# Reordered attention, shorter norms and block-by-block inner tiles in a two-layer encoder trunk on eight cores

### What is the reference?

```python
D_MODEL, D_FF, HG_HEADS, EPS = 1024, 4096, 8, 1e-6

def _rmsnorm(x, gain):
    y = x * lax.rsqrt(jnp.mean(x * x, axis=-1, keepdims=True) + EPS)
    return y * gain

def _hgrn2_mixer(h, w_in, w_out, g_norm, lb):
    ...                                     # o: (B, T, heads, 128) from the recurrence
    o = o * lax.rsqrt(jnp.mean(o * o, axis=-1, keepdims=True) + EPS) * g_norm
    o = o * jax.nn.silu(heads(zg))
    return o.reshape(B, T, HG_V_DIM) @ w_out

# layer 0, then the shared keys and values, then layer 1
x = x + g1 * _hgrn2_mixer(_modulate(_rmsnorm(x, norm_mix[0]), sh1, sc1), ...)
h = _modulate(_rmsnorm(x, norm_mlp[0]), sh2, sc2)
x = x + g2 * (jnp.square(jax.nn.relu(h @ mlp_w1[0])) @ mlp_w2[0])
k, v = jnp.split(_modulate(_rmsnorm(x, kv_norm), kv_shift, kv_scale) @ kv_w + kv_b, 2, axis=-1)
x = x + g1 * _swa_sink_mixer(_modulate(_rmsnorm(x, norm_mix[1]), ...), k_band, v_band, ...)
x = x + g2 * (jnp.square(jax.nn.relu(h @ mlp_w1[1])) @ mlp_w2[1])
return _rmsnorm(x, final_norm)
```

### What does the change do?

It has seven parts, each with its core of the diff.

1. Head norms: the norm factor is one Newton step from `rs`, an approximate reciprocal square root. Before, the refined factor was formed first and then multiplied by `gnorm` and by the gate. Now `o * gnorm * gate` is formed first, ScalarE squares `rs`, and the last steps and the split run on pairs of heads.

```diff
-                eng.activation(rsz_b[:, half], rs_b[:, half], ACT.Copy, scale=-0.5 / P).then_inc(rs_step, 1)
+                eng.activation(rsz_b[:, half], rs_b[:, half], ACT.Square).then_inc(rs_step, 1)
...
-                refine(banks2[3 - 3 * g][:, 0:4 * OWN], P, rs_b[:, half], rsz_b[:, half], rst_b[:, half],
-                       (rs_step, 3 * g + 2), rs_done, 3 * g, (rs_step, 3 * g + 3))
-                eng.scalar_tensor_tensor(out=o, in0=o, scalar=col("gnorm"), in1=rs_b[...], ...)
-                eng.tensor_tensor(o_b[:, m, :], o_b[:, m, :], qg[...], ALU.mult)
+                eng.scalar_tensor_tensor(out=o, in0=o, scalar=col("gnorm"), in1=gates,
+                                         op0=ALU.mult, op1=ALU.mult).then_inc(on_done, 1)
...
+                eng.scalar_tensor_tensor(out=o, in0=rs_b[:, half], scalar=-0.5 / P, in1=o,
+                                         op0=ALU.mult, op1=ALU.mult).then_inc(on_done, 1)
...
+                eng.scalar_tensor_tensor(out=rst_b[:, half], in0=banks2[3 - 3 * g][:, 0:4 * OWN], scalar=P * EPS,
+                                         in1=rsz_b[:, half], op0=ALU.add, op1=ALU.mult).then_inc(rs_done, 1)
...
+                for p in (2 * g, 2 * g + 1):
...
+                    eng.scalar_tensor_tensor(out=pair, in0=rst_b[:, at], scalar=3.0 * P, in1=pair,
+                                             op0=ALU.subtract, op1=ALU.mult).then_inc(og_done, 1)
```

```diff
-                both(i, y_b[:, d % 2, :])
-                eng.scalar_tensor_tensor(out=x[:, d, :], in0=y_b[:, d % 2, :], scalar=mod(gate, d), in1=x[:, d, :],
-                                         op0=ALU.mult, op1=ALU.add).then_inc(xs_done, 1)
+                eng.scalar_tensor_tensor(out=y_b[:, d % 2, :], in0=product_bank(i)[:, OWN:2 * OWN], scalar=mod(gate, d),
+                                         in1=x[:, d, :], op0=ALU.mult, op1=ALU.add).then_inc(pa_t, 1)
+                eng.wait_ge(pa_t, i + 1)
+                eng.scalar_tensor_tensor(out=x[:, d, :], in0=product_bank(i)[:, 0:OWN], scalar=mod(gate, d),
+                                         in1=y_b[:, d % 2, :], op0=ALU.mult, op1=ALU.add).then_inc(pa_free, 1)
```

```diff
-            for f in range(FF_TILES):
+            for k in range(STEPS):
+                for f in range(4):
+                    inner_tile(f, range(k, k + 1))
+            for f in range(4):
+                inner_tile(f, range(STEPS, KT))
+            for f in range(4, FF_TILES):
+                inner_tile(f)
```

```diff
-                partial(OWN_AT["kv"] + t)
+                eng.activation(t_b[:, t % 2, :], product_bank(i)[:, OWN:2 * OWN], ACT.Identity, bias=col("kvb", t))\
+                   .then_inc(pa_t, 1)
...
-                both(i, y_b[:, t % 2, :])
-                eng.wait_ge(pa_free, i + 1)
-                eng.tensor_scalar(dst, y_b[:, t % 2, :], col("kvb", t), None, ALU.add).then_inc(kv_done, 1)
+                both(OWN_AT["kv"] + t, kTa[:, t, :] if t < 2 else vTa[:, t - 2, :])
```

```diff
+            queries(0)
             eng.wait_ge(pa_free, OWN_AT["kv"] + 4)
-            queries(0)
-            eng.wait_ge(kv_done, 4)
```

```diff
 # ScalarE
             exps(1)
-            hi_upto(u0 + 3)
             queries(1)
             turned(0)
             queries_turned(1)
+            hi_upto(u0 + 3)
+            turned(1)
+            heads_hi(0)
+            exps(2)
             hi_upto(u0 + 4)
-            turned(1)
-            exps(2)
-            heads_hi(0)
             exps(3)
...
 # VectorE
             maxima(0)
-            lo_upto(u0)
             maxima(1)
             sums(0)
-            lo_upto(u0 + 1)
             sums(1)
             lo_upto(u0 + 3)
+            normalised(0)
             maxima(2)
-            normalised(0)
-            lo_upto(u0 + 4)
+            heads_lo(0)
             maxima(3)
             normalised(1)
-            heads_lo(0)
+            lo_upto(u0 + 4)
+            heads_lo(1)
             sums(2)
-            heads_lo(1)
             sums(3)
...
 # TensorE
             att_out(1)
             rows_turn(0)
-            rows_turn(1)
             mixed(0)
             mixed(1)
+            rows_turn(1)
```

```diff
-                    eng.tensor_tensor_reduce(out=xn1[:, half], in0=xt[:, half], in1=xt[:, half], ...)
...
+            def row_squares(r):
+
+                for c in range(2):
+                    half = slice(c * BANK, (c + 1) * BANK)
+                    eng.wait_ge(y_step, 4 * r + 2 * c + 2)
+                    eng.activation(xn1[:, half], xt[:, half], ACT.Square, accum_out=stat[:, r, c:c + 1]).then_inc(f_sum, 1)
+                    eng.wait_ge(f_sum, 4 * r + 2 * c + 1)
+                    eng.activation(stat[:, 4 + r, c:c + 1], stat[:, r, c:c + 1], ACT.Identity,
+                                   bias=stat[:, 4 + r, 0:1] if c else eps[:, :], scale=1.0 / D).then_inc(f_sum, 1)
...
+            row_squares(1)
             eng.wait_ge(y_step, 10)
-            second_half(1, y1)
+            second_half(1, y1, y1)
+            eng.wait_ge(f_part, 2)
+            eng.dma_start(out[:, BANK:D], y1[:, BANK:D]).then_inc(out_done, 16)
```

More of the change, by code:

```diff
@@ L141 @@
 Z1 = (6, 7, 2, 3)
+STEPS = 5
 def build(nc, xT, weights, ada, cbc_in, cols, consts_in, spans_in, masks_in, fin_in, out):
@@ L297, in build @@
         og_done, ohi_done, o_split = sem("og_done"), sem("ohi_done"), sem("o_split")
-        x_fin_in, xs_done = sem("x_fin_in"), sem("xs_done")
+        x_fin_in = sem("x_fin_in")
         nsq_done, nsum_ready, nms_done, nrb_done = (sem(n) for n in ("nsq_done", "nsum_ready", "nms_done", "nrb_done"))
@@ L302, in build @@
         r_done, rhi_done, hid_ready = sem("r_done"), sem("rhi_done"), sem("hid_ready")
-        kv_done, vt_ready, va_done = sem("kv_done"), sem("vt_ready"), sem("va_done")
+        vt_ready, va_done = sem("vt_ready"), sem("va_done")
         xt_ready, xt_done, diag_done, row_ready, row_done = (sem(n) for n in ("xt_ready", "xt_done", "diag_done", "row_ready", "row_done"))
@@ L392, in product_bank, with query_bank @@
             return bank[6 + i % 2] if i < 2 * HEADS else bank[2 + i % 4] if i < OWN_AT["w1"] else bank[i % 4]
+        def query_bank(gq):
+            return bank[1 if gq else 6]
         def score_bank(a, half):
@@ L509, in _ @@
                 unit(u)
[L510 to L513, removed]
+            eng.wait_ge(f_step, 2)
+            eng.dma_start(out[:, 0:BANK], y1[:, 0:BANK]).then_inc(out_done, 16)
             eng.wait_ge(out_done, 32)
@@ L787, in head_rms, with gated_hi @@
                 eng.wait_ge(rs_step, 3 * g + 2)
-                eng.activation(rsz_b[:, half], rs_b[:, half], ACT.Copy, scale=-0.5 / P).then_inc(rs_step, 1)
[L790 to L793, removed]
+                eng.activation(rsz_b[:, half], rs_b[:, half], ACT.Square).then_inc(rs_step, 1)
+            def gated_hi(p):
+                eng.wait_ge(og_done, p + 1)
+                eng.activation(o_hl[:, 2 * p:2 * p + 2, 0:OWN], o_b[:, 2 * p:2 * p + 2, :], ACT.Copy).then_inc(ohi_done, 1)
             eng.preload_act_table_set("natural_log_exp_and_others")
@@ L799, in _, with norm @@
             gated_hi(0)
+            gated_hi(1)
             head_rms(1)
-            gated_hi(1)
-            def norm(stage, before):
+            gated_hi(2)
+            gated_hi(3)
+            def norm(stage, part, splits):
                 for d in range(KT):
-                    before(d)
-                    eng.wait_ge(xs_done, KT * stage + d + 1)
+                    splits(d)
+                    eng.wait_ge(pa_free, OWN_AT[part] + d + 1)
                     eng.activation(sq[:, d, :], x[:, d, :], ACT.Square).then_inc(nsq_done, 1)
@@ L824, in modulate @@
                     eng.activation(hi_of(k), src(k), ACT.Identity, bias=mod(shift, k)).then_inc(nhi_done, 1)
[L826 to L831, removed]
+            norm(0, "out", lambda d: hi_upto(PARTS["out"] + d + SPLIT))
             modulate(0, SH2, lambda k: xn[:, k, :], lambda k: hl[:, k, 0:OWN])
@@ L843, in _ @@
                 eng.activation(hid[:, 2 * j:2 * j + 2, 0:OWN], r_b[:, :, :], ACT.Copy).then_inc(rhi_done, 1)
[L845 to L851, removed]
+            norm(1, "w2", lambda d: hi_upto(PARTS["w2"] + 4 * d + 3 + SPLIT))
             modulate(KT, KSH, lambda k: xn[:, k, :], lambda k: hl[:, k, 0:OWN])
@@ L856, in _ @@
             for t in range(4):
-                partial(OWN_AT["kv"] + t)
+                i = OWN_AT["kv"] + t
+                eng.wait_ge(pa_ready, i + 1)
+                wait(eng, pa_free, i - 1)
+                eng.activation(t_b[:, t % 2, :], product_bank(i)[:, OWN:2 * OWN], ACT.Identity, bias=col("kvb", t))\
+                   .then_inc(pa_t, 1)
                 hi_upto(PARTS["kv"] + t + SPLIT)
@@ L867, in queries @@
                 eng.wait_ge(q_ready, gq + 1)
-                eng.activation(q_b[:, gq * BANK:(gq + 1) * BANK], bank[gq], ACT.Copy).then_inc(q_out, 1)
+                eng.activation(q_b[:, gq * BANK:(gq + 1) * BANK], query_bank(gq), ACT.Copy).then_inc(q_out, 1)
```

(95 more changed lines are left out.)

### Where does the old version spend its time?

The page is one execution under the profiler, slowest core; times in us unless marked ns, Lnnn a source line. Parts: engine busy times, 40 slices in busy tenths (PEclk is TensorE's granted clock), DMA queues, the critical chain, the costliest instruction groups (busy, mean ns, idle before and its releaser), DMA issues.

```text
span 726.4 us, 9470 instructions; the slowest of 8 cores (714.1 to 726.4 us)
## 1 busy us (share of the span) xinstructions
PE 646.1 (89%) x3480; PEld 557.2 (77%) x3480; DVE 571.4 (79%) x885; ACT 386.0 (53%) x567; POOL 74.8 (10%) x124
## 2 busy tenths in 40 slices
PE   3588999999999879979787999999978898999995
PEld 1366777887788769868686999999977676788784
DVE  1788787869978736895677999989979766799795
ACT  4522673354510458521465666655556755788672
POOL 0001012213133200000030000011320000000000
PEclk9899999999999879999988999999998969799998
DMA  8996656989999695420143688899993983799920
GB/s 261 338 313 179 201 163 206 268 264 314 291 313 334 196 303 189 155 79 30 43 127 136 225 274 262 265 295 331 342 323 92 309 326 115 194 337 340 323 81 29
DMA packets 45630, 166.43 MB, mean 229 GB/s; under 512 B 4960, under 2 KB 5088, under 8 KB 45584
## 3 DMA queue, kind: packets, MB, share of 16 engines
q1 hardware_dynamic: 31424, 114.18, 47.8%
q0 software_dynamic: 14160, 51.65, 22.9%
HBM read 165.28 MB, written 0.52 MB: 228 GB/s over the span
## 4 chain that ended last, share of the span: by engine, by line
PE 38%; issue 27%; DVE 18%; DMA 11%; ACT 4%; SPq 1%; POOL 0%; POOLq 0%; ACTq 0%; DVEq 0%
PE bank L1470 38%; DMA raw<-in_weights 5%; DMA raw<-in_ada 4%; DVE ada_raw L974 3%; DMA ada_raw<-in_ada 3%; DVE w_lo L967 2%; DVE raw L974 2%; DVE x_all L1041 1%; DVE e_b L1149 1%; ACT h L606 1%; DVE h L1049 1%; DVE ada_h L974 1%; SPq L488 1%; DVE bank L1082 1%; ACT w_hi L576 1%
## 5 line engine op out<-in xcount | busy, mean ns | idle before, releaser
L967 DVE TENSOR_TENSOR w_lo<-raw,w_hi 128x1024 fp32r<-128x1024 f32 x176 | 212.4, 1228 | 30.6 <-ACT w_hi L576 28.8
L1470 PE MATMUL bank<-w_hi,h 128*128 128x512 f32 x640 | 207.8, 406 | 14.6 <-ACT h L606 12.7
L576 ACT ACTIVATE w_hi<-raw 128x1024 fp32r<-128x1024 f32 x176 | 184.3, 1057 | 60.9 <-PE bank L1470 37.0
L1470 PEld LDWEIGHTS bank<-w_hi,h 128*128 128x128 f32 x640 | 120.9, 192 | 47.0 <-ACT h L606 16.0
L1470 PE MATMUL bank<-w_lo,h 128*128 128x512 f32 x320 | 126.7, 399 | 0.0
L1470 PE MATMUL bank<-hl,w_hi 128*128 128x384 f32 x288 | 89.1, 380 | 6.5 <-DVE hl L1275 6.5
L974 DVE CUSTOM_DVE_ANT_0 ada_raw<-ada_raw,cact 128x1024 f32<-128x1024 f32 x62 | 75.0, 1234 | 13.6 <-DMA ada_raw<-in_ada 13.5
L1470 PE MATMUL bank<-hl,w_lo 128*128 128x192 f32 x288 | 74.4, 258 | 0.0
L1470 PE MATMUL bank<-hid,w_hi 128*128 128x384 f32 x256 | 74.3, 364 | 0.0
L1470 PEld LDWEIGHTS bank<-w_lo,h 128*128 128x128 f32 x320 | 61.9, 194 | 13.8
L1470 PE MATMUL bank<-hid,w_lo 128*128 128x192 f32 x256 | 64.4, 252 | 0.0
(11 more groups left out here) (237 smaller groups left out, 993.3 us busy)
## 6 DMA issues: line engine op xcount, KB each, us to landing
raw<-in_weights SPq DMA_DIRECT2D x176, 512.0 KB, 6.6
ada_raw<-in_ada POOLq DMA_DIRECT2D x59, 512.0 KB, 7.3
raw<-in_ada POOLq DMA_DIRECT2D x37, 512.0 KB, 7.4
x_all<-in_xT SPq DMA_DIRECT2D x8, 512.0 KB, 11.0
ada_h<-in_ada SPq DMA_DIRECT2D x8, 512.0 KB, 17.2
raw_h<-in_weights SPq DMA_DIRECT2D x1, 2560.0 KB, 13.0
ada_raw<-in_ada SPq DMA_DIRECT2D x3, 512.0 KB, 17.3
ada_raw<-in_weights SPq DMA_DIRECT2D x1, 1536.0 KB, 18.1
```

The lines of the kernel that those rows point to most:

```text
L576: eng.activation(w_hi[:, v % SPLIT, :], raw_place(v), ACT.Copy).then_inc(hi_done, 1)
L967: eng.tensor_tensor(w_lo[:, v % SPLIT, :], raw_place(v), w_hi[:, v % SPLIT, :].bitcast(f32), ALU.subtract).then_inc(lo_done, 1)
L1470: return eng.matmul(o, a, b, start=start, stop=stop, skip_group_check=loose)
```

### What were the times without the change?

| what | value |
|---|---|
| time, median of 3 runs (lowest to highest) | 728.57 us (726.05 to 739.21) |
| time of the profiled execution | 728.21 us |
| span of its slowest core (fastest core 714.1) | 726.4 us |
| TensorE busy | 646.1 us (89%) |
| TensorE weight load busy | 557.2 us (77%) |
| VectorE busy | 571.4 us (79%) |
| ScalarE busy | 386.0 us (53%) |
| GpSimd busy | 74.8 us (10%) |
| mean granted TensorE clock, slowest core | 0.943 of full |
| read from HBM | 165.28 MB, 228 GB/s over the span |

### Faster or slower?

The kernel now needs 2.7% less time.

The changed kernel is faster: the ratio to the kernel before is 0.9734, with a 95% interval of 0.9682 to 0.9785. On 728.57 us that is 19.4 us less (15.7 to 23.2), or about 709 us, where 716.5 was forecast. The plain median of its four executions is 713.57 us (706.81 to 719.6).

The account below looks back on a forecast made before the run. The prediction took TensorE to bound the kernel almost everywhere the change acts, with its waits at seams and the low clock behind them to gain. Terms summed to 15.2 us, less 3 for give-back: 716.5 us, range 710 to 722.

Parts of the forecast that it names:

- Head norms: Head norms: TensorE's 4.1 us wait falls to 0.7, 3.4 less, and most of the low clock around it goes, 2 us.
- The 3 us taken off: Whole kernel: 3 us subtracted from the 15.2 us sum for what VectorE, nearly full, and the weight stream give back.
- The attention order of layer 1: Layer 1's attention: about 2 us from the copy of the second queries, 2.4 from the clock, perhaps 0.5 from the rest.
- The new row squares: End of the kernel: the second half's product can follow the first addition at once, 1.3 us.
- Stream tiles and block-by-block tiles: Two norms: dropped copy shortens chains about 0.3 us each, and TensorE works while the norm's blocks arrive; 1.5 together.
- First queries: Layer 1's attention: the first queries no longer wait for the key and value tiles, 2.1 us.
- ScalarE's earlier copy of the second queries: Layer 1's attention: the copy no longer waits behind two splits, so about 2 of the 2.8 us wait go.
- the rest of the order: Layer 1's attention: the remaining changes of order give perhaps 0.5 us.
- The clock's term: Behind the second queries' copy: ten microseconds at clock 0.52 lose nearly 5 us; half counted, 2.4.
- the way to a slower kernel that the prediction feared: Output-weight and row-square splits come too late, weights are fetched late, TensorE starves at lower clock: about 733 us.

### Why was the prediction right and wrong?

The direction was right and most of the places too, but the size was not: 12 us less were forecast and the ratio of 0.9734 says 19.4 (the traces 18.4). Three steps failed. The 3 us taken off for what VectorE and the weight stream would give back were not given back. The attention order of layer 1 was put at 4.9 us and gave 6.7, as its part at full clock was put at 2.5 and measured 4.3. The new row squares were counted at one place, 1.3 us, and gave 1.6 us at each of two.

The main cause of the gain is that TensorE stands still for less time at the seams between products, and runs behind some of them at full clock where it ran at half. The largest such seam is layer 1's attention: from the second queries to the first output product it took 22.9 us before and 16.2 us after, and 22.8 us again with the old order of ScalarE, VectorE and TensorE put back there.

- **Head norms: nearly right.** Forecast were 3.4 us of wait and 2 of clock. The wait fell from 4.1 to 1.0 us, the clock in the ten microseconds around it rose from 0.72 to 1.00, and the stage got 4.8 us shorter; with the old norms put back it was 3.9 us longer. It is 0.6 us short of the forecast. At the end of the stage a wait for GpSimd's sums of squares grew from 0.9 to 2.0 us (with the old norms put back it was 0.7 to 1.1), which would more than make up for it; no run removed this wait.
- **Stream tiles and block-by-block tiles: right in size, the mechanism open.** Forecast were 1.5 us together, 0.3 of it at each of two norms. The seams behind layer 0's two norms and the inner tiles got 0.2, 0.3 and 0.8 us shorter (medians of the cores), but the two waits behind the norms, from which the 0.3 were to come, stayed at 6.5 us. A wait for ScalarE's squares at the end of the output product did fall, from 1.7 to 1.1 us on most cores. No run took these parts apart, so that they made the gain is argued.
- **First queries: right, a little low.** 2.1 us were forecast, read on a core with a short wait; it was 2.1 to 3.1 us over the cores and is 0.4 now, and from keys and values to queries it takes 2.6 us less. No run undid this part.
- **Attention order: half of its mechanism was missed, and the term was too small.** The prediction gave 2 us to ScalarE's earlier copy of the second queries, 2.4 to the clock and 0.5 to the rest of the order. The clock's term, a guessed half of a loss of 5 us, came out right: with the old order and useless matmuls in the wait the stretch took 20.5 us in place of 22.8, 2.3 less. What is left is 4.3 us at full clock (20.5 against 16.2) where copy and rest were put at 2.5. The traces show two parts. With the old order VectorE idled 2.01 us for scores that came late, and it had read the fourth scores 18.2 us behind the second queries' first matmul, against 16.2 with the new one; these 2.0 us agree with the forecast for the copy, though no run moved the copy alone in the old order. The other 2.3 us the forecast put at 0.5: VectorE had a set of maxima and the second normalised rows ahead of the small operation on the first heads that the output product needs, and TensorE had the turn of those second rows ahead of the product and waited 2.35 us for them. In the new order that operation comes ahead of the fourth set of maxima and the turn behind the first two products, and the product starts as soon as the fourth scores are read. The prediction read TensorE's first wait and looked no further down the lists. Put back alone in the changed kernel, the late copy cost nothing on the three cores whose clock stayed at 1.00 (16.2 us) and 1.6 to 3.0 us where the clock fell, since VectorE, busy in 7.62 of 7.80 us, was the limit there: what one step is worth depends on the order of the others.
- **Row squares: one place was missed.** The prediction counted 1.3 us at the end; it was 1.6. The same code also stands ahead of layer 1's MLP, where it gave another 1.6. With the old row squares put back both 1.6 us came back, and 0.7 went off again, as the wait for the MLP's first input fell from 2.4 to 1.4 us.
- **The 3 us taken off were not given back.** They were meant for VectorE, called nearly full, and for the weight stream, and no row gave them a size: in the two stretches of ten microseconds that the prediction read, VectorE was busy for 5.82 and 5.48 us, though for 9.66 in the ten ahead of the second. From layer 1's first MLP product to the last matmul the two kernels take the same within half a microsecond (96.7 and 97.1 us). TensorE's wait for split weights behind 330 us is 1.5 us before (2.4 on one core) and 1.5 to 2.8 us after, so the way to a slower kernel that the prediction feared, late splits that starve TensorE, cost 1.3 us at most.

What was missed sums up: 1.8 us in the attention order (6.7 against 4.9), 1.9 in the row squares (3.2 against 1.3), 0.5 in the first queries and 3.0 taken off in vain, less 0.6 that the head norms and 0.2 that the tiles lacked, are 6.4 us; the traces' 18.4 us exceed the forecast sum of 12.2 by 6.2.

On the clock: in the kernel before, TensorE stood still for 2.8 us ahead of the turn of the second queries, and around that turn its granted clock fell to 0.50, which is 1.2 GHz, on all eight cores. With the wait filled by useless matmuls the clock stayed at 1.00 up to the first output product on seven cores and up to 2.2 us ahead of it on the eighth. The Trainium skill, "TensorE: Matmul & The Clock Gate", section "What's actually happening", says that the clock is gated by how busy the engine has lately been, and that activity releases it. The traces agree: filling the wait alone kept the clock up and took 2.3 us off the stretch.

### What carries over to other kernels?

When an engine waits at a seam, follow the list of whoever releases it, and the list of whoever feeds that one: a small operation that others wait for goes ahead of bulk work that nobody needs yet. Change the order on all engines together, since one engine's new order against another's old one was slower (stretch of 23.5 us) than all old (22.8). Price a wait of TensorE with the half clock that follows it, which useless matmuls in the gap can measure; measure past the next wait too, since the clock may fall there instead. And look for every call of a helper that a change touches, not only for the one at the end.

### What was not expected of the hardware?

- With ScalarE's copy of the second queries put back behind two weight splits and nothing else changed, TensorE waited 1.7 us for it on all eight cores. The granted clock fell to 0.50 behind that same wait on five cores and stayed at 1.00 on three, and this decided between 16.2 and up to 19.2 us from the second queries to the first output product. The Trainium skill, "TensorE: Matmul & The Clock Gate", section "What's actually happening", says of the window in which activity is watched that it "doesn't reset when your kernel starts"; this would let the cores differ, which the run agrees with but does not prove.
- Three matmuls with no use, 2.74 us in all, put into TensorE's wait in the old attention order, made the way from the second queries to the first output product 2.3 us shorter (22.8 to 20.5). Up to the last output product 1.1 us of it were left, as the clock fell later instead.
